# First gather of three token tiles with one-hot products for the last two, and earlier rows of the last norm

## What was changed

The list of the first gather is summed over token tiles 0 to 2 only, and the gather waits only for their stores. `near` gives two numbers for each place, whether a token was found (column 0) and which (column 1). The tokens of tiles 3 and 4 that belong to the first 128 places are taken straight from H2 by one-hot products, which add into the same banks; the gathered rows are then multiplied by a diagonal `FOUND` (identity times found) instead of being transposed. The one-hot matrix has 128 columns in place of 2 times 128. The unread products lie elsewhere: four in place of three ahead of `h2T` of tile 4, four ahead of `cum` of tile 4, two in place of nine ahead of the first tile's products. The first three `hidden` follow each other, and the work of VectorE, ScalarE and TensorE for blocks 0 to 3 is written out in a new order. The two rows of the last norm (512 KB each, broadcast to 128 partitions) are loaded right behind the store of the last H2 tile, no longer ahead of the tenth expert's weights.

```diff
-    plan += [... ("rt", 3), ("h2T", 4, 0), ("h2T", 4, 1), ("rt", 4)]
-    plan += [("cum", 3), ("near", 2), ("cum", 4), ("cnt",), ("near", 3), ("near", 4)]
+    plan += [... ("rt", 3), ("h2T", 4, 0), ("h2T", 4, 1)]
+    plan += [("near", 2), ("rt", 4), ("cum", 3), ("cum", 4), ("cnt",)]
...
         sp.dma_start(h2_d[SEQ:NTOK, :], H2[0:NS, 0, :]).then_inc(ev("h2_out0"), 16)
+        sp.dma_start(BC2[:, 0, :], I["ln2_g"].partition_broadcast(P)).then_inc(ev("rows2_in"), 16)
+        sp.dma_start(BC2[:, 1, :], I["ln2_b"].partition_broadcast(P)).then_inc(ev("rows2_in"), 16)
         sp.wait_ge(ev("rows_gathered0"), 16)
...
-            if i == 9:
-                sp.dma_start(BC2[:, 0, :], ...)
-                sp.dma_start(BC2[:, 1, :], ...)
...
         pool.wait_ge(ev("first_list"), 1)
-        pool.wait_ge(ev("h2_out0"), 16 * 3)
-        pool.wait_ge(ev("h2_out1"), 16 * 2)
+        pool.wait_ge(ev("h2_out0"), 16 * 2)
+        pool.wait_ge(ev("h2_out1"), 16)
         def gather(g):
             if g == 1:
+                pool.wait_ge(ev("h2_out0"), 16 * 3)
+                pool.wait_ge(ev("h2_out1"), 16 * 2)
...
+                if t == 2:
+                    link(dve.tensor_copy(ints[:, I_L:I_L + 1], NEAR[:, 1:2]))
                     dve.sem_inc(ev("first_list"), 1)
+                    ts(FOUND, ident, NEAR[:, 0:1], None, ALU.mult).then_inc(ev("found_up"), 1)
...
-        fillers = {("h2T", 4, 0): (3, 256), ("cum", 3): (1, 256), ("near", 3): (1, 256)}
+        fillers = {("h2T", 4, 0): (4, 256), ("cum", 3): (1, 256), ("cum", 4): (4, 256)}
...
+        def first_rows():
+            row_of = lambda k: banks[3 + k // 4][:, (k % 4) * P:(k % 4) * P + P]
+            nought = slice(32, 64)
+            for bank in (3, 4):
+                pe.matmul(banks[bank], con[nought, K_E8:K_E8 + P], con[nought, 0:512], start=True, stop=False)
+            for t in (3, 4):
+                n = rows_of(t)
+                pe.wait_ge(ev("near_hot"), 2 * t + 2)
+                for k in range(KT):
+                    pe.matmul(row_of(k), H2[0:n, t % 2, k:D:KT], HOT[0:n, t % 2, :], start=False, stop=False)
+            pe.wait_ge(ev("found_up"), 1)
+            pe.wait_ge(ev("rows_gathered0"), 16)
+            for k in range(KT):
+                last = pe.matmul(row_of(k), G[:, 0, k:D:KT], FOUND, start=False, stop=k % 4 == 3)
+            last.then_inc(ev("gt_full"), 1)
...
-        unread(9, 256)
-        gathered(0, 0, 16)
         unread(2, 256)
-        for b in range(NBLK + 2):
+        first_rows()
+        unread(2, 256)
+        for b in range(3):
+            hidden(b)
+        row_list()
+        hidden_flip(0)
+        hidden(3)
+        row_weights()
+        hidden_flip(1)
+        down(0)
+        spread()
+        hidden_flip(2)
+        down(1)
+        pe.wait_ge(ev("weights_up"), 1)
+        gathered(1, 1, 16)
+        for b in range(4, NBLK + 2):
```

More of the change, by code:

```diff
@@ L289, in full_plan @@
         plan += [("wo", t, 1)]
-    plan += [("wo", 4, 0), ("wo", 4, 1), ("near", 1), ("h2T", 3, 0), ("h2T", 3, 1), ("cum", 2), ("rt", 3), ("h2T", 4, 0), ("h2T", 4, 1), ("rt", 4)]
-    plan += [("cum", 3), ("near", 2), ("cum", 4), ("cnt",), ("near", 3), ("near", 4)]
+    plan += [("wo", 4, 0), ("wo", 4, 1), ("near", 1), ("h2T", 3, 0), ("h2T", 3, 1), ("cum", 2), ("rt", 3), ("h2T", 4, 0), ("h2T", 4, 1)]
+    plan += [("near", 2), ("rt", 4), ("cum", 3), ("cum", 4), ("cnt",)]
     return plan
@@ L460, in build_in @@
     WGAB = V(r0 + 821, 2 * NT)
-    HOT, SUMM = V(A_HOT, 2, 2, P), V(A_HOT + 4 * P, 3, NE)
-    AT01, OK01, NEAR = V(A_HOT + 4 * P + 48, 2), V(A_HOT + 4 * P + 50, 2), V(A_HOT + 4 * P + 52, 1)
+    HOT, SUMM = V(A_HOT, 2, P), V(A_HOT + 4 * P, 3, NE)
+    AT01, NEAR, FOUND = V(A_HOT + 4 * P + 48, 2), V(A_HOT + 4 * P + 50, 2), V(A_HOT + 2 * P, P)
     RSTDT, NMRT = sm(0, 5), sm(5, 5)
@@ L538, in build_in @@
     tile_behind = {max(4 * g - 2, 3): g for g in range(1, TILES)}
+    near_places = {0: (0, BLK * NB_AT[0]), 1: (BLK * NB_AT[0], TS)}
     far_buf = lambda p: (p + TILES) % 2
@@ L870, in _ @@
             room(sp, n)
-            if i == 9:
-                sp.dma_start(BC2[:, 0, :], I["ln2_g"].partition_broadcast(P)).then_inc(ev("rows2_in"), 16)
-                sp.dma_start(BC2[:, 1, :], I["ln2_b"].partition_broadcast(P)).then_inc(ev("rows2_in"), 16)
             expert_weights(sp, e, 0, n % RING)
@@ L1348, in rows_up, with rows_out @@
             act.activation(HG[:, z, 0:4, :], quarter_tiles(banks[3]), ACT.Copy).then_inc(ev("gt_a"), 1)
+        def rows_out(d):
+            if d >= SENT:
+                return
+            act.wait_ge(ev("dn_full"), d + 1)
+            if d >= YRS:
+                act.wait_ge(*stored(d - YRS))
+            if d == 0:
+                act.wait_ge(ev("weights_up"), 1)
+            act.activation(YR[:, yr_of(d), :], banks[6 + d % 2][:, 0:256], ACT.Copy, scale=WBLK[:, d:d + 1]).then_inc(ev("yo_up"), 1)
         rows_up(0, 0)
@@ L1354, in _ @@
             act.activation(HEB[:, b % 3, :], banks[b % 3][:, gate_half(turn_of[b])], ACT.Silu).then_inc(ev("he_silu"), 1)
+            if b == 3:
+                rows_out(0)
             if b in tile_behind:
@@ L1357, in _ @@
                 rows_up(g, g % 2)
[L1358 to L1365, removed]
+            if b > 2:
+                rows_out(b - 2)
         nov = act.value_load(ints[0:1, I_NOV:I_NOV + 1], min_val=0, max_val=NOV)
@@ L1594, in near_rows @@
             dve.sem_inc(at.free(("cum", t)), 1)
[L1595 to L1598, removed]
+            link(stt(AT01[0:n], SLM[0:n, t, 0:2], -float(TS), con[0:n, K_BASE:K_BASE + 2], ALU.add, ALU.add))
+            link(tt_(AT01[0:n], AT01[0:n], MSK[0:n, t, 0:2], ALU.mult))
             if t >= 2:
                 dve.wait_ge(*at.full(("near", t - 2)))
-            tt_(HOT[0:n, t % 2], AT01[0:n].unsqueeze(2).broadcast_to([n, 2, TS]), RCON[0:n, R_LO:].unsqueeze(1).broadcast_to([n, 2, TS]),
-                ALU.is_equal).then_inc(ev("near_hot"), 1)
+            for e in range(2):
+                a, b = near_places[e]
+                hot = tt_(HOT[0:n, t % 2, a:b], AT01[0:n, e:e + 1].broadcast_to([n, b - a]), RCON[0:n, R_LO + a:R_LO + b], ALU.is_equal)
+                hot.then_inc(ev("near_hot"), 1)
         def place_tokens(ps):
@@ L1670, in further_tiles @@
             done(dve.tensor_copy(ints[:, I_NOV:I_NOV + 1], TEXP[:, NE - 1:NE]))
-            sel = CMP[:, 0:NOV, :]
+            sel = CMP2[:, 0:NOV, :]
             link(tt_(sel, TEXP.unsqueeze(1).broadcast_to([P, NOV, NE]),
@@ L1947, in _ @@
                 if t == 0:
-                    link(dve.tensor_copy(NEAR, ps[:, 0:1]))
-                elif t < 4:
-                    link(tt_(NEAR, NEAR, ps[:, 0:1], ALU.add))
-                else:
-                    link(tt_(NEAR, NEAR, ps[:, 0:1], ALU.add))
-                    link(dve.tensor_copy(ints[:, I_L:I_L + 1], NEAR))
+                    link(dve.tensor_copy(NEAR, ps[:, 0:2]))
+                else:
+                    link(tt_(NEAR, NEAR, ps[:, 0:2], ALU.add))
+                dve.sem_inc(at.free(key), 1)
+                if t == 2:
+                    link(dve.tensor_copy(ints[:, I_L:I_L + 1], NEAR[:, 1:2]))
                     dve.sem_inc(ev("first_list"), 1)
-                dve.sem_inc(at.free(key), 1)
+                    ts(FOUND, ident, NEAR[:, 0:1], None, ALU.mult).then_inc(ev("found_up"), 1)
             if kind == "rt":
@@ L1971, in list_up, with places_up @@
             dve.sem_inc(ev("list_int"), 1)
+        def places_up():
             link(ts(LTMP, LIST, 0.0, con[:, K_LEFT:K_LEFT + 1], ALU.is_equal, ALU.mult))
@@ L1977, in list_up @@
             dve.sem_inc(ev("places_known"), 1)
-            further_tiles()
         def weights_up():
@@ L2039, in kept_hot, with hidden_up, flipped_up @@
             link(tt_(OHT[k], KOFF[:, k, :].unsqueeze(2).broadcast_to([P, NT, TS]), RCON[:, R_LO:].unsqueeze(1).broadcast_to([P, NT, TS]), ALU.is_equal))
-        for b in range(NBLK + 2):
[L2042 to L2046, removed]
+        def hidden_up(b):
+            dve.wait_ge(ev("he_silu"), b + 1)
+            tt_(HEB[:, b % 3, :], HEB[:, b % 3, :], banks[b % 3][:, up_half(turn_of[b])], ALU.mult).then_inc(ev("he_ready"), 1)
+        def flipped_up(b):
+            dve.wait_ge(ev("flip_full"), b + 1)
+            dve.tensor_copy(HETB[:, b % 2], banks[5][:, 0:P].rearrange("p (c t) -> p c t", t=BLK)).then_inc(ev("het_up"), 1)
+        hidden_up(0)
+        hidden_up(1)
+        weigh_rows()
+        list_up()
+        flipped_up(0)
+        hidden_up(2)
+        places_up()
+        weights_up()
+        flipped_up(1)
+        further_tiles()
+        spread_up()
+        flipped_up(2)
+        hidden_up(3)
+        rows_up(1, 1)
+        for b in range(4, NBLK + 2):
             if b < NBLK:
-                dve.wait_ge(ev("he_silu"), b + 1)
-                tt_(HEB[:, b % 3, :], HEB[:, b % 3, :], banks[b % 3][:, up_half(turn_of[b])], ALU.mult).then_inc(ev("he_ready"), 1)
```

(18 more changed lines are left out.)

## The computation

```python
x = layer_norm(ALPHA * x + (1 + g1) * (merged @ w_o), ln1_g, ln1_b)
h2 = x * (1 + sc2) + sh2
scores = sigmoid(h2 @ w_router)
# one group of four experts is chosen for a token, then its top two; the two weights sum to 1
y = 0
for e in range(16):
    he = silu(h2 @ w_e_gate[e]) * (h2 @ w_e_up[e])
    y = y + gate[..., e:e + 1] * (he @ w_e_down[e])
x = layer_norm(ALPHA * x + (1 + g2) * y, ln2_g, ln2_b)
```

## Where the time went without the edit

| | |
|---|---|
| time, median of 3 runs | 1038.35 us (1035.55 to 1040.6) |
| time of the profiled execution | 1047.34 us |
| its span | 1045.5 us |
| TensorE (PE) busy | 1003.7 us, 96% |
| VectorE (DVE) busy | 548.0 us, 52% |
| ScalarE (ACT) busy | 198.9 us, 19% |
| GpSimd (POOL) busy | 254.4 us, 24% |
| bytes moved by DMA | 214.98 MB, mean 206 GB/s |
| chain that ended last | PE 86%, DVE 6%, DMA 3%, issue 3%, ACT 1% |

### One profiled run, no edit

How to read it: one execution, slowest core, us unless ns; L and a number is a source line. 1 busy time by engine, 2 the same in 40 slices (tenths; PEclk the granted TensorE clock), 3 DMA queues, 4 the chain that set the end, 5 groups by cost and what they waited for, 6 DMA issues and landing times.

```text
span 1045.5 us, 23523 instructions
## 1 busy us (share of the span) xinstructions
PE 1003.7 (96%) x9535; PEld 722.8 (69%) x9535; DVE 548.0 (52%) x1381; ACT 198.9 (19%) x474; POOL 254.4 (24%) x284
## 2 busy tenths in 40 slices
PE   6999999999999999899999999999999999999995
PEld 5777777567776767567777764577876678667764
DVE  2122999983367888967446715587133121011137
ACT  2110112113232333232211100111111111111104
POOL 0100003634121223132435610001212122421123
PEclk9999999999999999999999999977999999999998
DMA  9964744644505215114081338243899999899995
GB/s 300 327 135 138 220 163 151 214 165 150 203 11 174 69 51 178 40 30 124 12 213 49 121 116 337 71 191 111 326 390 404 351 396 411 323 392 396 394 267 113
DMA packets 94003, 214.98 MB, mean 206 GB/s; under 512 B 23572, under 2 KB 48407, under 8 KB 89797
## 3 DMA queue, kind: packets, MB, share of 16 engines
q1 hardware_dynamic: 78388, 186.20, 50.0%
q0 software_dynamic: 6672, 19.67, 6.4%
q10 hardware_dynamic: 8841, 7.64, 2.6%
HBM read 201.12 MB, written 16.92 MB: 209 GB/s over the span
## 4 chain that ended last, share of the span: by engine, by line
PE 86%; DVE 6%; DMA 3%; issue 3%; ACT 1%; ACTq 0%; SPq 0%; POOL 0%; POOLq 0%; DVEq 0%
PE banks L2121 37%; PE banks L2540 15%; PE banks L2562 8%; PE banks L2135 6%; PE banks L2155 5%; PE banks L2125 3%; DMA arena<-in_w_ada 2%; PE banks L2243 1%; DMA arena<-expert_rows 1%; PE banks L2549 1%; PE banks L2522 1%; PE banks L2173 1%; PE banks L2371 1%; PE banks L2412 1%; DVE arena L1460 1%
## 5 line engine op out<-in xcount | busy, mean ns | idle before, releaser
L2121 PE MATMUL banks<-arena 128*128 128x288 f32 (+6 forms) x1774 | 427.9, 396 | 4.6 <-PE banks L2243 1.7
L2121 PEld LDWEIGHTS banks<-arena 128*128 128x128 f32 (+1 forms) x1774 | 318.0, 191 | 107.4 <-issue 30.2
L2540 PE MATMUL banks<-arena 128*32 128x256 f32 x3136 | 186.3, 380 | 1.8 <-issue 1.8
L2540 PEld LDWEIGHTS banks<-arena 128*32 128x32 f32 x3136 | 129.1, 109 | 47.3 <-issue 4.1
L2049 DVE TENSOR_TENSOR arena<-arena,banks 128x128 f32<-128x128 f32 x49 | 14.1, 288 | 220.0 <-ACT arena L1354 219.7
L2562 PE MATMUL banks<-arena 128*32 128x256 f32 x1568 | 101.8, 379 | 2.2 <-issue 1.9
L1052 POOL DMA_INDIRECT expert_rows<-arena,ints x44 | 43.0, 977 | 195.4 <-ACT arena L1365 191.3
L994 POOL TENSOR_SCALAR arena<-arena 128x288 f32<-128x288 f32 x46 | 45.4, 987 | 168.1 <-ACT arena L1276 101.8
L1431 DVE SCALAR_TENSOR_TENSOR arena<-arena 128x512 f32<-128x512 f32 x120 | 81.9, 742 | 0.0
L2562 PEld LDWEIGHTS banks<-arena 128*32 128x32 f32 x1568 | 61.4, 109 | 23.2 <-issue 6.7
L2135 PE MATMUL banks<-arena 128*128 128x288 f32 x256 | 65.1, 409 | 1.0 <-DVEq L1449 1.0
(11 more groups left out here) (325 smaller groups left out, 1026.6 us busy)
## 6 DMA issues: line engine op xcount, KB each, us to landing
arena<-in_w_e_gate SPq DMA_DIRECT2D x16, 2048.0 KB
arena<-in_w_e_up SPq DMA_DIRECT2D x16, 2048.0 KB
arena<-in_w_e_down SPq DMA_DIRECT2D x16, 2048.0 KB
arena<-in_w_ada SPq DMA_DIRECT2D x8, 2048.0 KB, 9.7
arena<-in_w_in SPq DMA_DIRECT2D x8, 2048.0 KB, 9.8
arena<-in_w_ada SPq DMA_DIRECT2D x8, 1024.0 KB, 11.6
arena<-in_x_prompt SPq DMA_DIRECT2D x8, 512.0 KB, 7.2
arena<-in_w_in SPq DMA_DIRECT2D x14, 256.0 KB, 8.8
```

What stands on the lines that cost most here:

```text
L2121: last = pe.matmul(out, a, b, start=k == 0, stop=k == len(pairs_) - 1)
L2540: last = pe.matmul(out, HG[:, g % 2, k, a:a + BLK], both_weights(i, k, c), start=k == 0, stop=k == KT - 1)
```

## Timing with the edit

Change in run time: +0.47%.

The change makes the kernel slower by half a per cent: 1043.88 us median against 1039.36 us before, 20 runs each, ratio 1.0047 with a 95% interval of 1.0033 to 1.006. One execution of after took 2081.91 us; it is left out of the ratio. The profiled execution took 1043.96 us.

A forecast was written before the change was run, and what follows sets the result against it. TensorE was taken to bound the stretch ahead of the experts, full DMA engines the expert stage. About 1 us or nothing gained in the first and 2.3 us in the second gave about 3 us: 1038.35 to 1035.3 us, range 1030 to 1041.

The forecast's parts named there:

- The gather would be issued near 702 us, be in place near 708, and no longer decide: Ahead of the experts: a list of three tiles lets the gather issue near 702 us instead of 708.78; TensorE's work then decides.
- The new records would take 6.4 us at the high clock and 10.6 us at the low one: First gathered tile on TensorE: 48 product records replace eight transposes, at 0.13 us each (high clock) or 0.22 us (low).
- The first block would start between 714 and 720 us, in the middle about 1 us early: First expert block, 717.02 us before: 3 us earlier to 3 us later by the clock; middle about 1 us gained or nothing.
- the start of the banks: Ahead of the first tile's products: two products of 512 columns start the banks and add about 1.7 us on TensorE.
- 14 unread records that go: TensorE ahead of the experts: 18 unread records of 6.92 us shrink to four, while ten are put elsewhere.
- the late end: First block near 720 us, 3 us later, if the clock stays at 0.50 until 708 us.
- The early end: First block at about 714 us, 3 us earlier, with the clock high.
- The low clock could make it worse: Ahead of the experts: the clock, 0.50 from 698 to 708 us, might stay low through the 48 new records.
- The norm rows cost TensorE about 2.3 us in the weight stream: Tenth expert: the rows' 1 MB costs 2.7 us of full DMA stream; 2.3 of 3.4 us idle counted as gained.
- Three hidden blocks in a row free the first slots 4 us earlier, which helps: Start of the expert stage: three hidden blocks in a row free the first slots about 4 us earlier.
- The other side: Low clock through 48 records, first block 6 us late, stage's idle time not weights: 1044 us; slower by over 0.5%: 0.09.

## Review

### Why the prediction was wrong

The main cause of the slower time: the first expert block starts some 6 us later, since TensorE, which already set the start, was given 48 product records of 0.26 us each, 12.4 us in a row, in place of eight transposes of 1.05 us in all. Without the 16 products for the late tiles (32 of the records) the kernel took 1036.9 us in place of 1043.9; with all of them kept but their weights read from neighbouring columns, which puts the features in another order, 1039.1 us.

- **The gather would be issued near 702 us, be in place near 708, and no longer decide.** Right: issued at 702.99, landed 5.3 us later, near 708.3, and its rows were first used at 718.2, with TensorE busy all the time between.
- **The new records would take 6.4 us at the high clock and 10.6 us at the low one.** This is the step that failed. They took 12.4 us, more than at the low clock of the forecast, in both profiles of the changed kernel. I had taken the price at the high clock from the transposes, which read the same strided columns at 0.13 us a record, and the price at the low clock from products with neighbouring columns. A product with a strided f32 weight is neither: 0.26 us a record at either clock. The Trainium skill ("SBUF — State Buffer", Specifications (TRN2)) says that SBUF has lines of 16 bytes, that full bandwidth needs two hits per line, and that each crossing to a new line is paid for; every eighth f32 value is 32 bytes further on, and the product weights of this trace agree, 308 to 340 ns a load against 190 ns of neighbouring columns at the high clock. The transposes don't show it: 192 ns with the same stride.
- **The first block would start between 714 and 720 us, in the middle about 1 us early.** It started at 723.65. Counted from the flips of token tile 3, it came after 32.4 us in place of 26.4 in the mean of two profiles of the old kernel. The terms that the forecast names do not give its range. With its lower price for the records they come to 5.5 us later: 6.4 us more for the records and 1.7 for the start of the banks, 1.05 less for the transposes, 5.4 less for 14 unread records that go and 3.8 more for ten that come elsewhere (0.38 us each, from 6.92 us for 18). It did not name the last two one-hot products of the old list, which fall away with one unread product (1.79 and 1.22 us at 706.26 and 705.25 in the old kernel); with them the sum is 2.4 us later, near the late end. The early end needs a faster clock from 698 us on, with no row for what that saves. With the 12.4 us measured in place of 6.4 the same sum gives 8.4 us later; 5.5 to 6.6 were measured, with a mean clock of 0.79 in place of 0.50 from 698 to 708 us. By the forecast's own prices at the clocks that the 48 records met (ten at 1.00, 38 at 0.50) they would have taken 9.7 us. A high clock all through would still not have brought 6.4: the first ten took 0.26 us each at 1.00.
- **The low clock could make it worse.** It was granted, 0.50 from 696 to 698, from 703 to 705 and from 713 to 722 us. In the profile of the changed kernel with only the norm rows put back it held nearly throughout from 703 to 727 us, and the same work took 36.2 in place of 32.4 us. So it explains up to 4 us between single executions, in the unread products and the start of the banks above all, and hardly anything of the price of the 48 records.
- **The norm rows cost TensorE about 2.3 us in the weight stream.** The traces bear out the mechanism and the size. In a second execution of the old kernel the group of four blocks with the tenth expert takes 24.9 us in place of 22.9, behind a gap of 1.79 us. With the rows moved alone the gap was gone in the trace and the kernel took 1036.9 us against 1038.7; with them put back into the changed kernel, the gap came back and the kernel took 1046.5 in place of 1043.9 us. All three profiles with the rows in the stream have the long group, none of the five with the rows moved has it. The times alone do not prove it: the interval of the first ratio, 0.9961 to 1.0012, includes no gain, and those of the second pair overlap.
- **Three hidden blocks in a row free the first slots 4 us earlier, which helps.** Not seen. The next weights were issued 10.6 us behind the first block (734.28) in the changed kernel and 15.3 us (732.35) in the old one, so they did come 4.7 us sooner by that count, but no block waited for weights there before. What the new order brought instead was a wait of 0.82 us for ScalarE's copy of the second tile. The whole stretch from the first block to the third tile took 42.1 us in place of 41.7 and 40.1 in two profiles of the old kernel. No run isolates the new order.
- **The other side was seen and given too little.** For the other side the forecast named 1044 us, with a first block 6 us late by the low clock and nothing gained from the norm rows, and gave 9% to slower by over 0.5%. That 1043.9 us were measured is in part luck: the first block was 6 us late mainly for another reason, the norm rows did pay back 2 us, and the stretch behind the first block lost about 1 us that no term foresaw. The loss was 0.47%.

What remains of the gather's own benefit is nothing that can be measured in this form: without the late tiles' products the early gather gives a stretch of 25.9 us against 26.4, and a time within the error of the norm rows' move alone (1036.91 and 1036.86 us). The start of the banks and the 16 records for the gathered rows, 2.7 and 4.2 us there, stand where the unread products stood.

### What to carry to other kernels

Before a transfer's wait is bought off with work on the engine behind it, look at what that engine does in the wait: here 7 us of unread products could have gone, but only if less than 7 us of real products took their place. Price such products by a row of the same operation with the same access pattern; a transpose of strided f32 columns at 0.13 us a record says nothing of a product with those columns as weights, at 0.26. A small load in the middle of a stream that keeps the DMA engines full is worth moving to an idle time, even when its own transfer looks cheap (1 MB here, 2 us in the traces).

### What the runs showed of the hardware that was not expected

- f32 product records with weights at a step of 32 bytes took 0.26 us at a granted clock of 1.00 (2.4 GHz) and at 0.50 (1.2 GHz) alike; with neighbouring columns 0.12 us (16 records in 1.89 us, 718.81 to 720.70) and 0.22 to 0.23 us.
- 16 such records with 64 rows of weights (token tile 4) took 4.12 us, and 16 with 128 rows 4.13 us (starts at 709.98, 714.11 and 718.23 us). The Trainium skill ("TensorE: Matmul & The Clock Gate", LDWEIGHTS) says that the time of a weight load goes by its columns, not its rows; the trace agrees.
- In both profiles of the changed kernel the granted clock stood at 1.00 when the strided products began (709.98 and 711.32 us) and fell to 0.50 some 2.4 us into them (712.4 and 713.8), with TensorE shown busy throughout. It was back at 1.00 about 1 us ahead of the first block. With neighbouring columns it rose from 0.50 to 1.00 near 717.5, within the same products. That the slow weight loads brought the clock down is not shown: in the first of these profiles it also fell to 0.50 within unread products, whose weights are neighbouring columns (near 695.3 us).
- One gap of 2.17 us in the experts' stretch was followed by a fall of the clock to 0.50 for about 3 us, from 890.0 to 893.3 (the changed kernel with the norm rows put back), which made a block of 3.46 us one of 5.35; a gap of 1.79 us (the old kernel, second profile) was not, and the block took 3.66.
